# A ring of 23 weight slots for 21 in a decoder trunk on eight cores, by letting buffers share places

## The diff under test

The ring has 23 slots of its own for 21. The 8 KB of a partition that this takes are found so: the own tokens that the queries are made of move out of HT into XOHL, which shares a place with the mixed values' OTH and OTL; HT (turned rows of the first FFN) lies where QT (scaled queries) was, and XSQUARES and YS lie there too; the inverse norms of the keys lose their buffer RK and are made in the slot of KN that the keys go to; three tables of the attention share a place with BOTH and the window table; WARM lies over buffers of the attention, so that the filler matmuls after it take the identity in bf16, 128 columns wide, twice as many. GpSimd makes BOTH only after the keys' sums. The plans of ScalarE and VectorE are put in a slightly other order. Left out below: waits whose count changes with the constants, the renaming of HT to XOHL, one new semaphore and the wait for BOTH ahead of its use.

```diff
@@ -60,15 +60,15 @@
 
 
 ACT_PLAN = [
-    ("const",), ("th", 0), ("th", 1), ("sq", 0), ("fhi", 0, 0), ("fhi", 0, 1), ("th", 2), ("th", 3), ("fhi", 1, 0),
-    ("fhi", 1, 1), ("sq", 1), ("th", 4), ("th", 5), ("fhi", 2, 0), ("fhi", 2, 1), ("th", 6), ("th", 7), ("sq", 2),
-    ("sq", 3), ("sq", 4), ("xoh",), ("hi", "q", 0, 0), ("sq", 5), ("hi", "q", 0, 1), ("sq", 6), ("hi", "q", 0, 2), ("qsq",),
+    ("const",), ("th", 0), ("th", 1), ("sq", 0), ("fhi", 0, 0), ("fhi", 0, 1), ("th", 2), ("th", 3), ("sq", 1),
+    ("fhi", 1, 0), ("fhi", 1, 1), ("th", 4), ("th", 5), ("sq", 2), ("fhi", 2, 0), ("fhi", 2, 1), ("th", 6), ("th", 7),
+    ("sq", 3), ("sq", 4), ("sq", 5), ("hi", "q", 0, 0), ("xoh",), ("hi", "q", 0, 1), ("hi", "q", 0, 2), ("sq", 6), ("qsq",),
     ("sq", 7), ("hi", "v", 0, 0), ("hi", "v", 1, 0), ("hi", "v", 0, 1), ("hi", "v", 1, 1), ("hi", "q", 0, 3), ("ksq", 0),
     ("rv",), ("hi", "q", 1, 0), ("vout", 0, 0), ("hi", "k", 3), ("ksq", 1), ("qsqr", 0), ("rk", 0), ("rq", 0),
     ("vout", 0, 1), ("vout", 0, 2), ("ksq", 2), ("hi", "q", 1, 1), ("rk", 1), ("hi", "q", 1, 2), ("hi", "k", 4),
     ("hi", "v", 2, 0), ("hi", "v", 3, 0), ("rk", 2), ("vout", 0, 3), ("ksq", 3), ("hi", "v", 2, 1), ("hi", "v", 3, 1),
     ("hi", "k", 5), ("qs", 0), ("rk", 3), ("ksq", 4), ("hi", "q", 1, 3), ("vout", 1, 0), ("hi", "k", 6), ("ksq", 5),
-    ("log", 0), ("qsqr", 1), ("hi", "k", 7), ("rk", 4), ("rq", 1), ("vout", 1, 1), ("prob", 0), ("rk", 5), ("log", 1),
+    ("log", 0), ("qsqr", 1), ("hi", "k", 7), ("rk", 4), ("rq", 1), ("vout", 1, 1), ("prob", 0), ("log", 1), ("rk", 5),
     ("vout", 1, 2), ("log", 2), ("ksq", 6), ("prob", 1), ("qs", 1), ("hi", "wo", 0, 0), ("vout", 1, 3), ("hi", "wo", 0, 1),
     ("log", 3), ("rk", 6), ("mixh", 0), ("hi", "wo", 0, 2), ("hi", "wo", 0, 3), ("hi", "wo", 1, 0), ("ksq", 7), ("prob", 2),
     ("mixh", 1), ("hi", "wo", 1, 1), ("log", 4), ("prob", 3), ("mixh", 2), ("log", 5), ("rk", 7), ("prob", 4), ("mixh", 3),
@@ -77,15 +77,15 @@
 ]
 
 DVE_PLAN = [
-    ("tl", 0), ("tl", 1), ("flo", 0, 0), ("flo", 0, 1), ("tl", 2), ("tl", 3), ("flo", 1, 0), ("flo", 1, 1), ("add", 1),
-    ("tl", 4), ("tl", 5), ("flo", 2, 0), ("flo", 2, 1), ("tl", 6), ("tl", 7), ("xos",), ("add", 2), ("xol",), ("add", 3),
-    ("lo", "q", 0, 0), ("lo", "q", 0, 1), ("add", 4), ("lo", "q", 0, 2), ("add", 5), ("add", 6), ("add", 7),
-    ("lo", "v", 0, 0), ("lo", "v", 1, 0), ("lo", "v", 0, 1), ("lo", "v", 1, 1), ("lo", "q", 0, 3), ("e2",), ("ksql", 0),
-    ("lo", "q", 1, 0), ("e2own",), ("small",), ("ms", 0), ("lo", "k", 3), ("ksql", 1), ("qred", 0), ("kn", 0), ("qn", 0),
+    ("tl", 0), ("tl", 1), ("flo", 0, 0), ("flo", 0, 1), ("tl", 2), ("tl", 3), ("add", 1), ("flo", 1, 0), ("flo", 1, 1),
+    ("tl", 4), ("tl", 5), ("add", 2), ("flo", 2, 0), ("flo", 2, 1), ("tl", 6), ("tl", 7), ("xos",), ("add", 3),
+    ("lo", "q", 0, 0), ("xol",), ("lo", "q", 0, 1), ("lo", "q", 0, 2), ("add", 4), ("add", 5), ("add", 6), ("add", 7),
+    ("e2own",), ("lo", "v", 0, 0), ("lo", "v", 1, 0), ("lo", "v", 0, 1), ("lo", "v", 1, 1), ("lo", "q", 0, 3), ("e2",),
+    ("ksql", 0), ("lo", "q", 1, 0), ("small",), ("ms", 0), ("lo", "k", 3), ("ksql", 1), ("qred", 0), ("kn", 0), ("qn", 0),
     ("ms", 1), ("ksql", 2), ("lo", "q", 1, 1), ("kn", 1), ("ms", 2), ("lo", "q", 1, 2), ("lo", "k", 4), ("lo", "v", 2, 0),
     ("lo", "v", 3, 0), ("kn", 2), ("ksql", 3), ("lo", "v", 2, 1), ("lo", "v", 3, 1), ("lo", "k", 5), ("ms", 3), ("kn", 3),
-    ("ksql", 4), ("lo", "q", 1, 3), ("ms", 4), ("lo", "k", 6), ("ksql", 5), ("soft", 0), ("qred", 1), ("lo", "k", 7),
-    ("qn", 1), ("kn", 4), ("ms", 5), ("kn", 5), ("soft", 1), ("soft", 2), ("ksql", 6), ("lo", "wo", 0, 0), ("ms", 6),
+    ("ksql", 4), ("lo", "q", 1, 3), ("lo", "k", 6), ("ksql", 5), ("ms", 4), ("soft", 0), ("qred", 1), ("lo", "k", 7),
+    ("qn", 1), ("kn", 4), ("ms", 5), ("soft", 1), ("kn", 5), ("soft", 2), ("ksql", 6), ("lo", "wo", 0, 0), ("ms", 6),
     ("lo", "wo", 0, 1), ("kn", 6), ("mixl", 0), ("lo", "wo", 0, 2), ("lo", "wo", 0, 3), ("soft", 3), ("ksql", 7),
     ("mixl", 1), ("lo", "wo", 1, 0), ("soft", 4), ("ms", 7), ("mixl", 2), ("soft", 5), ("kn", 7), ("mixl", 3),
     ("lo", "wo", 1, 1), ("soft", 6), ("mixl", 4), ("soft", 7), ("mixl", 5), ("lo", "wo", 1, 2), ("lo", "wo", 1, 3),
@@ -140,7 +140,7 @@
 
 A_SLOTS, K_SLOTS, Z_SLOTS = 3, 4, 2
 
-RAW_SLOTS, HI_SLOTS = 21, 6
+RAW_SLOTS, HI_SLOTS = 23, 6
 
 ROOMS = {
     "TOKEN": (8, max(USED["k", PAIRS - 1], USED["v", 3, 1])),
@@ -207,7 +207,6 @@
         return sb(name, [P, count, ITEM], where=where), lows
 
     with ctx:
-        WARM = sb("WARM", [P, 256], BF16)
         VEC = sb("VEC", [P, KT + 2])
         GAINS = sb("GAINS", [P, 3 * KT])
         GQK = sb("GQK", [P, 1])
@@ -215,17 +214,16 @@
         IDENT = sb("IDENT", [P, P])
         IDENTB = sb("IDENTB", [P, P], BF16)
         MASKB = sb("MASKB", [P, QB, 2], BF16)
-        PAIRONES = sb("PAIRONES", [P, P], F32R)
-        NEGTRI = sb("NEGTRI", [P, P], F32R)
-        NEGBELOW = sb("NEGBELOW", [P, P], F32R)
+        with ExitStack() as attn:
+            PAIRONES = sb("PAIRONES", [P, P], F32R, attn)
+            NEGTRI = sb("NEGTRI", [P, P], F32R, attn)
+            NEGBELOW = sb("NEGBELOW", [P, P], F32R, attn)
+
         BOTH = sb("BOTH", [P, P])
+        TABLE = sb("TABLE", [OWN, GROUPS, MAIN])
         with ExitStack() as start:
             QN = sb("QN", [OWN, D], where=start)
         X = sb("X", [OWN, D])
-        with ExitStack() as squares:
-
-            XSQUARES = sb("XSQUARES", [OWN, D], where=squares)
-        HT = sb("HT", [P, KT, TWO], F32R)
         SS = sb("SS", [OWN, 6])
         SSUM = sb("SSUM", [OWN, 3])
         RT = sb("RT", [OWN, 3])
@@ -247,7 +245,6 @@
             KSQ = sb("KSQ", [P, SEQ], where=attn)
             KSQH = sb("KSQH", [P, SEQ], F32R, attn)
             KSQL = sb("KSQL", [P, SEQ], F32R, attn)
-            RK = sb("RK", [P, SEQ], where=attn)
             E2 = sb("EPSR2", [P, SEQ], where=attn)
             with ExitStack() as start:
                 XOT = sb("XOT", [P, KT, OWN], where=start)
@@ -260,26 +257,27 @@
             with ExitStack() as start:
                 XT = sb("XT", [P, KT, SEQ], where=start)
             V = [sb(f"V{h}", [P, BLOCKS, HALF], where=attn) for h in range(2)]
+
+            with ExitStack() as start:
+                XOHL = sb("XOHL", [P, KT, TWO], F32R, start)
+            OTH = sb("OTH", [P, PAIRS, OWN], F32R, attn)
+            OTL = sb("OTL", [P, PAIRS, OWN], F32R, attn)
             with ExitStack() as start:
                 XSQ = [sb(f"XSQ{s}", [P, SEQ], where=start) for s in range(3)]
                 SQSUM = sb("SQSUM", [P, SEQ], where=start)
+                WARM = sb("WARM", [P, 256], BF16, start)
             E = [sb(f"E{s}", [P, ZCOLS], where=attn) for s in range(Z_SLOTS)]
             A = [sb(f"A{s}", [P, ZCOLS], where=attn) for s in range(A_SLOTS)]
             SPH = sb("SPH", [P, ZCOLS], F32R, attn)
             SPL = sb("SPL", [P, ZCOLS], F32R, attn)
             QT = sb("QT", [P, PAIRS, OWN, 2], where=attn)
-            OTH = sb("OTH", [P, PAIRS, OWN], F32R, attn)
-            OTL = sb("OTL", [P, PAIRS, OWN], F32R, attn)
 
 
         with ExitStack() as later:
             for room in ("TOKEN", "KEY"):
                 ROOM_RAW[room], ROOM_LOW[room] = slots(room, ROOMS[room][0], later)
-
-            TABLE = sb("TABLE", [OWN, GROUPS, MAIN], where=later)
             SCALE = sb("SCALE", [P, HALF], where=later)
-            YS = sb("YS", [P, HALF], where=later)
-            sb("PAD", [P, 256], where=later)
+            S = sb("S", [P, 2, 256], where=later)
             for room in ("VALUE0", "VALUE1"):
                 ROOM_RAW[room], ROOM_LOW[room] = slots(room, ROOMS[room][0], later)
             with ExitStack() as second:
@@ -288,10 +286,16 @@
                 HT2 = sb("HT2", [P, KT, MAIN], where=second)
                 XF = sb("XF", [P, HALF], where=second)
                 X2 = sb("X2", [P, HALF], where=second)
+                PPT = sb("PPT", [P, KT, MAIN], where=second)
             FTT = sb("FTT", [P, FT, TWO], F32R, later)
-            S = sb("S", [P, 2, 256], where=later)
             F = sb("F", [P, 2, 256], where=later)
-            PPT = sb("PPT", [P, KT, MAIN], where=later)
+            sb("GAP", [P, (2 * OWN * PAIRS + (Z_SLOTS + A_SLOTS + 2) * ZCOLS - FT * TWO - HALF)], where=later)
+
+            with ExitStack() as squares:
+                XSQUARES = sb("XSQUARES", [OWN, D], where=squares)
+            with ExitStack() as squares:
+                YS = sb("YS", [P, HALF], where=squares)
+            HT = sb("HT", [P, KT, TWO], F32R, later)
             Y = YS
 
         def raw_slot(s):
...
@@ -459,7 +463,7 @@
                     sp.wait_ge(qt_done, 2)
                     sp.dma_start(X[:], xown_in).then_inc(xown_loaded, 16)
                 elif name == ("gu", 0, UNITS - 1, 0):
-                    sp.wait_ge(z_done, PAIRS)
+                    sp.wait_ge(tails_done, PAIRS)
```

(72 more changed lines are left out.)

## What the kernel has to compute

```python
def swiglu_ffn(h, w_gu, w_down):
    gu = jnp.einsum('bsd,df->bsf', h, w_gu)
    gate, up = gu[..., :D_FF], gu[..., D_FF:]
    return jnp.einsum('bsf,fd->bsd', jax.nn.silu(gate) * up, w_down)

def reference(...):
    for i in range(DEPTH):
        j = i // N_MIXERS
        h = rmsnorm(x, mix_norm[i])
        if i % N_MIXERS == 0:
            # q, k, v = h @ w_qkv; q and k each rmsnorm over their 64 channels;
            # z = q.k/8; A[t,s] = sigmoid(z_ts) * prod_(s<j<t) (1 - sigmoid(z_tj)); o = A @ v
            x = x + stick_breaking_attention(h, attn_w_qkv[j], attn_q_norm[j], attn_k_norm[j], attn_w_o[j])
        else:
            x = x + multiscale_pool_mixer(h, pool_w[j], pool_scale[j])
        h = rmsnorm(x, ffn_norm[i])
        x = x + swiglu_ffn(h, ffn_w_gu[i], ffn_w_down[i])
    return x
```

## The kernel as it stood

| what | value |
|---|---|
| time, median of 3 runs | 338.41 us (337.15 to 340.14) |
| the profiled execution's own time | 335.4 us |
| its span, slowest core (all cores) | 333.7 us (328.0 to 333.7) |
| busy: TensorE, VectorE, ScalarE | 317.9 (95%), 188.1 (56%), 181.6 us (54%) |
| TensorE's share of the chain that ended last | 90% |
| the DMA queue of the weights | 90.76 MB, 82.2% of 16 engines' span |
| the stretch from 127 to 146 us | granted clock 0.73 |

### One profiled run, no edit

How to read it: one execution, slowest core, us unless ns; L and a number is a source line. 1 busy time by engine, 2 the same in 40 slices (tenths; PEclk the granted TensorE clock), 3 DMA queues, 4 the chain that set the end, 5 groups by cost and what they waited for, 6 DMA issues and landing times.

```text
span 333.7 us, 4296 instructions; the slowest of 8 cores (328.0 to 333.7 us)
## 1 busy us (share of the span) xinstructions
PE 317.9 (95%) x1563; PEld 213.5 (64%) x1563; DVE 188.1 (56%) x281; ACT 181.6 (54%) x292; POOL 4.0 (1%) x18
## 2 busy tenths in 40 slices
PE   7699999999999998998989999999999899999993
PEld 5587787878888888986646666666666633334320
DVE  0799653672474369855779999898983401001000
ACT  2899354673562498555599787878890222111000
POOL 4000000000000000000000000000000000000000
PEclk9799999999999999679999999999999999999999
DMA  7999999481200168989999999999999999999981
GB/s 153 310 318 361 333 344 308 152 320 67 89 36 2 63 229 252 326 268 279 372 324 302 365 312 341 336 349 325 314 329 341 341 339 314 330 346 327 346 309 36
DMA packets 25748, 91.03 MB, mean 273 GB/s; under 512 B 3192, under 2 KB 3552, under 8 KB 25728
## 3 DMA queue, kind: packets, MB, share of 16 engines
q1 hardware_dynamic: 25728, 90.76, 82.2%
HBM read 90.48 MB, written 0.26 MB: 272 GB/s over the span
## 4 chain that ended last, share of the span: by engine, by line
PE 90%; DVE 3%; ACT 3%; DMA 2%; issue 1%; DVEq 0%; SPq 0%; ACTq 0%
PE PS L1008 20%; PE PS L1010 20%; PE PS L1009 20%; PE PS L1288 11%; PE PS L1323 6%; PE PS L1117 3%; PE PS L1146 2%; DMA XT<-in_x_t 2%; PE PS L1130 1%; PE PS L1132 1%; PE PS L1308 1%; DVE RAW_LOW L756 1%; PE PS L1264 1%; ACT HIGH_LOW L513 1%; PE PS L1234 1%
## 5 line engine op out<-in xcount | busy, mean ns | idle before, releaser
L756 DVE TENSOR_TENSOR RAW_LOW<-RAW,HIGH_LOW 128x1024 fp32r<-128x1024 f32 x66 | 78.2, 1221 | 10.0 <-ACT HIGH_LOW L513 9.9
L513 ACT ACTIVATE HIGH_LOW<-RAW 128x1024 fp32r<-128x1024 f32 x66 | 66.5, 1051 | 13.2 <-PE PS L1010 12.0
L1008 PE MATMUL PS<-HIGH_LOW,HT 128*80 128x512 f32 x104 | 41.6, 400 | 1.2 <-DVE RAW_LOW L756 1.1
L1010 PE MATMUL PS<-HIGH_LOW,HT 128*80 128x512 f32 x104 | 41.0, 395 | 0.0
L1008 PE MATMUL PS<-HH,HIGH_LOW 128*128 128x512 f32 x64 | 25.9, 404 | 3.6 <-DVE RAW_LOW L765 3.6
L1009 PE MATMUL PS<-RAW_LOW,HT 128*80 128x512 f32 x74 | 29.1, 394 | 0.0
L1010 PE MATMUL PS<-HH,RAW_LOW 128*128 128x512 f32 x64 | 25.7, 402 | 0.0
L1009 PE MATMUL PS<-HL,HIGH_LOW 128*128 128x512 f32 x64 | 25.5, 399 | 0.0
L1008 PE MATMUL PS<-HIGH_LOW,HH 128*128 128x512 f32 x64 | 25.2, 394 | 0.0
L1010 PE MATMUL PS<-HIGH_LOW,HL 128*128 128x512 f32 x64 | 25.0, 390 | 0.0
L1009 PE MATMUL PS<-RAW_LOW,HH 128*128 128x512 f32 x64 | 24.9, 390 | 0.0
(11 more groups left out here) (193 smaller groups left out, 547.1 us busy)
## 6 DMA issues: line engine op xcount, KB each, us to landing
RAW<-in_weights SPq DMA_DIRECT2D x108, 512.0 KB, 14.5
TOKEN<-in_weights SPq DMA_DIRECT2D x31, 512.0 KB, 14.3
VALUE<-in_weights SPq DMA_DIRECT2D x12, 512.0 KB, 13.2
KEY<-in_weights SPq DMA_DIRECT2D x9, 512.0 KB, 12.3
HIGH<-in_weights SPq DMA_DIRECT2D x6, 512.0 KB, 19.1
XT<-in_x_t SPq DMA_DIRECT2D x4, 512.0 KB, 10.0
XOT<-in_x_q_t SPq DMA_DIRECT2D x1, 320.0 KB, 12.2
QN<-in_x_q SPq DMA_DIRECT2D x1, 320.0 KB, 15.4
```

The source lines that it names most:

```text
L513: nc.scalar.activation(high(name), raw(name), ACT.Copy).then_inc(w_hi, 1)
L756: nc.vector.tensor_tensor(low(name), raw(name), high(name).bitcast(F32), ALU.subtract).then_inc(w_lo, 1)
L1008: nc.tensor.matmul(out_, lh, rh, start=start, stop=False)
L1010: return nc.tensor.matmul(out_, ll, rh, start=False, stop=stop)
```

## Expected

It took late transfers, for whose last items TensorE waits, as the bound, then TensorE's own pace. Of 3.1 us earlier transfers it counted 2.5 us, side terms adding little: 338.4 - 2.5 = 335.9 us, range 333.0 to 339.0.

## On the chip

The kernel now needs 0.92% less time.

The changed kernel takes 336.99 us (median of 21 runs, 333.59 to 362.75), the kernel before, run beside it, 339.61 us. The ratio is 0.9908, 95% interval 0.9883 to 0.9933: the changed kernel is 0.9% faster.

What follows compares the result with a forecast made beforehand.

Steps and rivals of the forecast that it cites:

- The size of the term: Transfers of weights: two more slots let 1.05 MB land from 60 to 127 us, ending transfers 3.1 us earlier; likeliest gain 2.5 us.
- the sum: Whole kernel: the unprofiled median less the likeliest gain, 338.4 - 2.5 = 335.9 us.
- The step that missed: Last projection: TensorE waits 1.2 us on one core, 3.2 us on core 5; earlier transfers leave only its own pace.
- The guess that the unprofiled runs wait somewhat more: TensorE's waits for data may be somewhat larger unprofiled, as that median lies about 3 us above the profiled execution.
- The side terms: Sharing of places adds little: fillers fit their gap, mean squares lose no long wait, tail identity and table load come in time.
- The 44 narrow fillers: Gap before the scaled table: they replace 22 wide ones of 2.58 us, take 2.95 us and still fit.
- a new order would starve TensorE: First keys or between scores and tails: some 2 us more idling, clock falls, about 341 us; slower by over 1% 0.08.

## Review

### Why the prediction was right, and where a step missed

**The main cause.** The kernel became 0.9% faster because two more slots let about 1 MB of weights land between 60 and 127 us, when the DMA engines were at a share of 0.34, instead of behind everything else. In the traces the eight cores had moved 215 GB/s for 208 up to 127 us, 0.9 MB more. From about 127 us on the queue is saturated, and TensorE, which eats the items of the second FFN faster than they come, waits for the last of them. With the ring alone put back from 23 slots to 21, the cores at full clock (a mean granted clock of 0.965 or more) end at 331.5 us, against 331.4 us for the kernel before; with 23 slots but the old order of the stages they end at 328.4 us, 3.1 us earlier. At full clock the rest of the change brings nothing that these runs can measure.

**The size of the term held.** The prediction priced two items at 3.1 us of transfer (3.2 us at the 331 to 333 GB/s of its rows) and took 2.5 us of it as the gain. The medians differ by 2.6 us, the ratio of 0.9908 is worth 3.1 us, the changed kernel's cores ended 2.7 us (2.2 to 3.2) earlier than those of the kernel before on one chip, a ring cut by two more slots cost 3.5 us, and two useless transfers in the saturated stretch cost 2.9 us. At full clock it is one exchange rate, about 3 us for two items, seen from several sides. The predicted 335.9 us against the measured 336.99 is 1.1 us low; the kernel before had a median of 339.6 us beside the changed one and not the 338.4 us that the sum started from, which is 1.2 us more.

**The step that missed: how much TensorE waits.** The prediction read the waits for data off one trace, 1.2 us on one core and 3.2 us on another, and said that 3.1 us of earlier transfers would cover them and leave TensorE's own pace. They were not covered. The trace after shows 1.5 to 4.8 us on its cores, as that execution moved 327 to 332 GB/s from 172 to 257 us where the one before had 330 to 335, and its lead of 0.9 MB at 127 us was gone by 257; on core 0, the lower rate from 127 to 257 us is worth 3.2 us of backlog. Even with 23 slots and the old order some 1.1 us of wait were left on the mean, and with 19 slots there were 7.2 us. The waits in the one trace of before, 2.6 us on the mean of its cores, were perhaps small for that kernel: with 21 slots and the rest of the change, another execution had 3.8 us. That would explain why nearly the full 3.1 us arrived, as there was more waiting to take away than the trace showed; the kernel before was traced only once, so it is not shown. The guess that the unprofiled runs wait somewhat more, made from a gap of 3 us between the median and the profiled execution, went the right way; that the gap is waiting for data no run shows, and so the closeness of 2.5 us to the measured gain is in part luck.

**The side terms held.** The 44 narrow fillers took 2.63 us, less than the 2.95 us allowed (eleven times the 0.27 us that it goes by is 2.97), and ended 0.48 us before the scaled table was there. The prediction feared that a new order would starve TensorE and so let its clock drop. Nothing shows such an effect. From 127 to 146 us the clock is at 0.73 on the slowest core of either trace. The drop came on three cores of the trace after, on one of the trace before, and with 23 slots and the old order on two of the six cores at full clock. A core without it is idle as long: in the trace after, TensorE is busy 17.81 of these 19 us on core 4, at a clock of 1.00, and 17.83 us on core 3, at 0.73; so what sets it off is not shown. Over whole sets of executions a mean clock below 0.985, which also counts drops elsewhere, was as common before (42% and 25% of the cores at full clock, on two chips) as in the changed kernel (21% of 150 cores, 17% of 12).

**Where the gain stops.** The traces point to TensorE's pace as the bound. At a granted clock near 0.90 seven of eight cores of the changed kernel had no wait for data left in the last projection, and the gain was 1.1 us instead of 2.7. That these 1.1 us come from the slots is not shown: at that clock, on another chip, the changed kernel with 21 slots ended 0.9 us (0.4 to 1.4) before the kernel before, and with 23 slots and the old order 1.6 us (0.2 to 2.4).

### What to carry to other kernels

When a transfer queue is saturated to the end and idle earlier, count the bytes that a change moves across the border between the two stretches: here they were worth their transfer time. That can hold only until the consumer's waits are used up, and the buffers that decide it are those that hold items across the idle stretch. A consumer that looks 95% busy can still be tied to transfers, since its short waits all lie in one late stage. Read such waits, and the transfer rate, on every core and in more than one execution; a change of 1% in the rate over 200 us is 2 us, most of what this change is worth.

### What the runs showed of the hardware

The rate at a full DMA share isn't a constant. In the traces before and after, at a share of 0.99 to 1.01, the cores moved 327 to 335 GB/s from 172 to 257 us, and one kernel's cores differed from each other by up to 5 GB/s in one execution. The Trainium skill, in "DMA: Bandwidth & Descriptors", section Specifications, gives a limit of about 358 GB/s for a core's share of its memory stack; the traces stay 6 to 9% below it.

Where TensorE's mean granted clock was near 0.90, and not 0.965 or more, the kernel before ended 5% later, at 347.9 us for 331.1 us on one chip. Core 2 of the changed kernel in such an execution, and below it core 2 of the kernel before at full clock:

```profile
60.00:127.00 67.00, 67.00 (x291) 55.93 (x290) 30.33 (x47) 33.26 (x52) 0.00 (x0) 0.81 0.33 100
172.00:257.00 85.00, 83.95 (x378) 54.18 (x377) 77.05 (x90) 69.45 (x94) 0.00 (x0) 0.98 1.00 331
```

```profile
60.00:127.00 67.00, 66.99 (x357) 56.28 (x356) 37.45 (x59) 41.40 (x67) 0.00 (x0) 1.00 0.38 132
172.00:257.00 85.00, 83.86 (x398) 54.80 (x396) 72.95 (x86) 62.15 (x82) 0.00 (x0) 1.00 1.00 334
```

In the attention the clock is at 0.81 and TensorE gets through 291 matmuls for 357 in the same 67 us, while in the first FFN it is at 0.98. The DMA engines moved 331 GB/s in the first FFN for 334, so the slower clock hardly slows the transfers, and the items catch up with TensorE. With 21 slots and two extra transfers between 60 and 90 us, the cores near 0.90 waited 0.3 us on the mean in the last projection, so the waits that a larger ring could take away are mostly gone already at that clock.
